# Routing on transposed affinities, with the embedding projection inside it, and a projection stage with early units

### What does this kernel compute?

```python
h += concat(NA_heads, Diff_heads)(rmsnorm(h) @ w_in) @ w_out          # w_in: 1024 x 3072
aff = softmax(rmsnorm(h, g_moe) @ w_router, axis=-1)                   # 2048 tokens x 16 experts
g, idx = lax.top_k(aff.T, 256)                                         # every expert takes its 256 tokens
y = expert_swiglu(xs[idx]) * g;  h += segment_sum(y, idx)
h += sigmoid(rmsnorm(h, g_ple) @ w_ple_gate) * (p @ w_ple_proj)        # p: 2048 x 256
out = rmsnorm(h, g_final)
```

### What does the change do?

In project the 16 tiles are turned with the units of chunk 0 between them from tile 4 on, w_hi and w_lo get three sets (the third lies over the x buffers), and the V chunks are multiplied two at a time with 512 moving columns. In route the affinities are turned so that a partition holds one expert's tokens of two groups of eight tiles, and a matmul with a matrix of equal experts adds the counts; flags for above and equal are ranked in one pass; a slot number is split into a digit of 32 and a digit of 8, each with its own one-hot matrix. route also loads w_ple_proj and p, splits them, and multiplies them in pieces of eight matmuls between the counts, storing the result to the new array pp, 2048 by 1024. gated_ple reads pp instead of p and has two gate accumulators. Most loops of project and all of route are written out.

```diff
+        with nc.sbuf_tensor("pr_xt", [P, GRP, D], F32) as xt:
+            pass
+        w_all = m.sb("w_all", [P, SETS, 2, KB, CW], F32R)
+        w_hi = [w_all[:, SETS - 1 - r, 0, :, :] for r in range(SETS)]
+        w_lo = [w_all[:, SETS - 1 - r, 1, :, :] for r in range(SETS)]
...
+            def load_w(c):
+                b = c % 2
+                col = c if c % HALF_CHUNKS < 4 else c - c % HALF_CHUNKS + 9 - c % HALF_CHUNKS
+                if c >= 2:
+                    sp.wait_ge(wlo_ready, c - 1)
+                sp.dma_start(wst[b][:, :, :], w_v[:, :, col * CW:(col + 1) * CW]).then_inc(w_loaded[b], 16)
...
-            first_apart(pe, TILES // GRP, group)
-            pe.wait_ge(lo_ready, 2 * TILES)
...
-            def tokens(n, b):
-                ws = (w_hi[b], w_lo[b])
-                for u in range(UNITS):
-                    unit(n, u)
-                    for a2 in range(2):
-                        t = 2 * u + a2
-                        mm = products(out[:, u % 4, a2 * CW:(a2 + 1) * CW], lambda a, k: hs[a][:, k, t * P:(t + 1) * P],
-                                      lambda c, k: ws[c][:, k, :])
-                    mm.then_inc(out_ready, 1)
...
+            def feature_half(c, u, first, last):
+                ws = (w_hi[c % SETS], w_lo[c % SETS])
+                ft, tg = split(u)
+                return products(out[:, u % 4, :], lambda a, k: ws[a][:, k, ft * P:(ft + 1) * P],
+                                lambda b, k: hs[b][:, k, tg * BANK:(tg + 1) * BANK], first, last)
+
+            for n in range(GRP):
+                turn(n)
+            pe.wait_ge(wlo_ready, 1)
+            for u in range(UNITS):
+                pe.wait_ge(out_free, u + 1)
+                pe.wait_ge(lo_ready, 2 * GRP * (u // 2 + 1))
+                feature_half(0, u, 0, KB // 2)
+                if u < 6:
+                    turn(GRP + 2 * u)
+                feature_half(0, u, KB // 2, KB).then_inc(out_ready, 1)
+                if u < 6:
+                    turn(GRP + 2 * u + 1)
+
+            for c in range(1, CHUNKS):
+                if c % HALF_CHUNKS < 4:
+                    pe.wait_ge(wlo_ready, c + 1)
+                    for u in range(UNITS):
+                        pe.wait_ge(out_free, c * UNITS + u + 1)
+                        feature_half(c, u, 0, KB).then_inc(out_ready, 1)
+                else:
+                    pe.wait_ge(wlo_ready, (c // HALF_CHUNKS + 1) * HALF_CHUNKS)
+                    r = SETS - 1 - (c - c % HALF_CHUNKS + 5) % SETS
+                    for u in range(UNITS):
+                        t = (c % HALF_CHUNKS - 4) * UNITS + u
+                        pe.wait_ge(out_free, c * UNITS + u + 1)
+                        products(out[:, u % 4, :], lambda a, k: hs[a][:, k, t * P:(t + 1) * P],
+                                 lambda b, k: w_all[:, r:r + 2, b, k, :]).then_inc(out_ready, 1)
...
+            sp.dma_start(w_st[:, :, :], w_ple_proj[0].rearrange("(k p) d -> p k d", p=P)).then_inc(w_loaded, 16)
+
+            def load(n):
+                if n >= 4:
+                    sp.wait_ge(plo_ready, n - 3)
+                sp.dma_start(p_in[n % 4][:, :], p_emb[0, 0, n * P:(n + 1) * P, :]).then_inc(p_loaded[n % 4], 16)
...
+            identity_steps(pool, ident, ident_ready)
+            pool.memset(same[:, :], 0.0).then_inc(same_ready, 1)
+            for k in range(1 - PER_T, PER_T):
+                pool.wait_ge(same_ready, k + PER_T)
+                pool.affine_select(out=same[:, :], in_=same[:, :], compare_op=ALU.not_equal, fill=1.0, base=-k * E,
+                                   pattern=[[1, P]], channel_multiplier=-1).then_inc(same_ready, 1)
...
+            pool.wait_ge(whi_ready, 1)
+            pool.tensor_tensor(w_lo[:, :, :], w_st[:, :, :], w_hi[:, :, :].bitcast(F32), ALU.subtract).then_inc(wlo_ready, 1)
+            low(0)
+            low(1)
...
+            for e in BY_POOL:
+                pool.wait_ge(hot_hi_ready, 1 + e // (E // 2))
+                pool.tensor_tensor(hot_pay[:, e, :, :, :],
+                                   hot_hi[:, e, :, :].unsqueeze(3).to_broadcast([P, TILES, HI, NPAY]),
+                                   payload[:, e, :, :].unsqueeze(2).to_broadcast([P, TILES, HI, NPAY]), ALU.mult
+                                   ).then_inc(hot_pool_ready, 1)
+            low(TILES - 1)
...
+            thresh = kept[:, TRIES:TRIES + 1]
+            for i in range(ROUNDS):
+                own(dve.tensor_tensor(cand[:, :].bitcast(I32), thresh.bitcast(I32).to_broadcast([P, TRIES]), bits[:, :],
+                                      ALU.bitwise_or))
+                for c in range(TRIES):
+                    ins = dve.tensor_scalar(tried[:, :], aff_t[:, :], cand[:, c:c + 1], None, ALU.is_ge, ALU.add,
+                                            accum_out=tried_count[:, c:c + 1])
+                    if c < TRIES - 1:
+                        own(ins)
+                    else:
+                        ins.then_inc(counted, 1)
+                own(dve.tensor_scalar(bits[:, :], bits[:, :], STEP, None, ALU.logical_shift_right))
                 dve.wait_ge(counts_ready, i + 1)
...
+                own(dve.scalar_tensor_tensor(out=kept[:, 0:TRIES], in0=c_ps[:, 0:TRIES], scalar=CAP - 0.5, in1=cand[:, :],
+                                             op0=ALU.is_ge, op1=ALU.mult))
+                own(dve.tensor_reduce(thresh, kept[:, :], AX.X, ALU.max))
...
+            dve.tensor_copy(found[:, :], thresh.to_broadcast([P, P])).then_inc(found_ready, 1)
+            dve.wait_ge(found_turned, 1)
+            lowest = over_tiles(c_ps[:, P:P + E])
+            own(dve.tensor_tensor(flags[:, 0, :, :], aff[:, :, :], lowest, ALU.is_gt))
+            dve.tensor_tensor(flags[:, 1, :, :], aff[:, :, :], lowest, ALU.is_equal).then_inc(flags_ready, 1)
+            dve.memset(tiles_before[:, :, 0, :], 0.0).then_inc(steps, 1)
+            done[0] += 1
+            dve.wait_ge(steps, done[0])
+            dve.wait_ge(sums_ready, 1)
...
+            own(dve.tensor_tensor(slot[:, :, :], rank[:, 1, :, :], over_tiles(need[:, :]), ALU.min))
+            own(dve.tensor_tensor(slot[:, :, :], slot[:, :, :], rank[:, 0, :, :], ALU.add))
+            own(dve.scalar_tensor_tensor(out=slot[:, :, :], in0=slot[:, :, :], scalar=1.0, in1=taken[:, :, :],
...
+            for g in range(E // GROUP):
+                es = slice(g * GROUP, (g + 1) * GROUP)
+                dve.tensor_tensor(hot_lo[:, es, :, :],
+                                  iota_s[:, :].unsqueeze(1).unsqueeze(1).to_broadcast([P, GROUP, TILES, LO]),
+                                  lo_e[:, es, :].unsqueeze(3).to_broadcast([P, GROUP, TILES, LO]), ALU.is_equal
+                                  ).then_inc(hot_lo_ready, 1)
+                for e in range(g * GROUP, (g + 1) * GROUP):
+                    if e not in BY_POOL:
+                        dve.tensor_tensor(hot_pay[:, e, :, :, :],
+                                          hot_hi[:, e, :, :].unsqueeze(3).to_broadcast([P, TILES, HI, NPAY]),
+                                          payload[:, e, :, :].unsqueeze(2).to_broadcast([P, TILES, HI, NPAY]), ALU.mult
+                                          ).then_inc(hot_pay_ready, 1)
+            dve.wait_ge(slots_ready, 1)
+            for q in range(P // LO):
...
+            def turn_p(n):
+                pe.wait_ge(plo_ready, n + 1)
+                if n >= 1:
+                    pe.wait_ge(p_t_ready, n)
+                for part_hl in range(2):
+                    for k in range(PB):
+                        t = pe.transpose(t_ps[:, (part_hl * PB + k) * P:(part_hl * PB + k + 1) * P],
+                                         p_hl[n % 2][:, part_hl, k * P:(k + 1) * P], ident[:, :])
+                t.then_inc(p_turned, 1)
+
+            def project_p(count):
+                for i in range(made[0], min(made[0] + count, TILES * TILE_MMS)):
+                    n, half, j = i // TILE_MMS, i // (TILE_MMS // 2) % 2, i % (TILE_MMS // 2)
+                    k, (a, b) = j // 3, ((0, 0), (0, 1), (1, 0))[j % 3]
+                    if i % TILE_MMS == 0:
+                        pe.wait_ge(p_t_ready, n + 1)
+                        if n + 1 < TILES:
+                            turn_p(n + 1)
+                    if j == 0 and n >= 1:
+                        pe.wait_ge(pp_copied, 2 * n + half - 1)
+                    mm = pe.matmul(pp_ps[:, half, :], p_t[n % 2][:, a, k, :], (w_hi, w_lo)[b][:, k, half * BANK:(half + 1) * BANK],
+                                   start=(j == 0), stop=(j == TILE_MMS // 2 - 1))
+                    if j == TILE_MMS // 2 - 1:
+                        mm.then_inc(pp_ready, 1)
+                made[0] += count
...
+            pe.wait_ge(same_ready, 2 * PER_T)
+            for i in range(ROUNDS):
                 pe.wait_ge(counted, i + 1)
...
+                pe.matmul(c_ps[:, 0:TRIES], same[:, :], tried_count[:, :], start=True, stop=True).then_inc(counts_ready, 1)
+                if i == 0:
```

(182 more changed lines are left out.)

469 lines of the change are left out of this document (212 added, 257 removed).

### Where does the old version spend its time?

How to read it: one execution, slowest core, us unless ns; L and a number is a source line. 1 busy time by engine, 2 the same in 40 slices (tenths; PEclk the granted TensorE clock), 3 DMA queues, 4 the chain that set the end, 5 groups by cost and what they waited for, 6 DMA issues and landing times. The chain is left out here.

```text
span 3494.3 us, 59825 instructions
## 1 busy us (share of the span) xinstructions
PE 3128.6 (90%) x20120; PEld 2772.4 (79%) x20120; DVE 1720.7 (49%) x3199; ACT 1347.3 (39%) x1895; POOL 962.1 (28%) x1030
## 2 busy tenths in 40 slices
PE   6999998699689999995996379999999999995998
PEld 4889888588578888984775269899998999895787
DVE  4111111466477767764444765545555555553444
ACT  4000000477477767772221023444443444342322
POOL 2111110345277777772111230001000110010000
PEclk8999999899899999997997569999999999998999
DMA  4222221533355454433331036666666675664221
GB/s 141 73 72 70 72 72 58 149 112 110 95 159 155 140 151 142 132 113 136 120 120 72 0 132 206 203 205 206 215 200 208 202 230 186 213 204 151 80 81 59
DMA packets 307038, 475.89 MB, mean 136 GB/s; under 512 B 40430, under 2 KB 245230, under 8 KB 296174
## 3 DMA queue, kind: packets, MB, share of 16 engines
q1 hardware_dynamic: 288494, 436.66, 38.1%
q0 software_dynamic: 9216, 33.56, 4.1%
q10 hardware_dynamic: 9216, 4.20, 0.4%
HBM read 388.71 MB, written 85.65 MB: 136 GB/s over the span
## 5 line engine op out<-in xcount | busy, mean ns | idle before, releaser
L1937 DVE TENSOR_TENSOR ex_w_lo<-ex_w_st,ex_w_hi 128x2048 fp32r<-128x2048 f32 x192 | 440.4, 2295 | 346.3 <-ACT ex_w_hi L1884 346.3
L2027 PE MATMUL ex_gu_ps<-ex_xt_hi,ex_w_hi 128*128 128x256 f32 x2048 | 574.4, 280 | 13.2 <-PE ex_y_ps L2049 10.9
L2029 PE MATMUL ex_gu_ps<-ex_xt_hi,ex_w_lo 128*128 128x256 f32 x2048 | 571.4, 279 | 0.0
L2028 PE MATMUL ex_gu_ps<-ex_xt_lo,ex_w_hi 128*128 128x256 f32 x2048 | 571.3, 279 | 0.0
L1884 ACT ACTIVATE ex_w_hi<-ex_w_st 128x2048 fp32r<-128x2048 f32 x192 | 366.9, 1911 | 483.2 <-PE ex_y_ps L2049 175.7
L2027 PEld LDWEIGHTS ex_gu_ps<-ex_xt_hi,ex_w_hi 128*128 128x128 f32 x2048 | 385.0, 188 | 20.0 <-issue 20.0
L2029 PEld LDWEIGHTS ex_gu_ps<-ex_xt_hi,ex_w_lo 128*128 128x128 f32 x2048 | 385.4, 188 | 0.0
L2028 PEld LDWEIGHTS ex_gu_ps<-ex_xt_lo,ex_w_hi 128*128 128x128 f32 x2048 | 384.1, 188 | 0.0
L1119 DVE CUSTOM_DVE_ANT_0 df_probs<-df_s_ps,df_bias,df_nmax 128x512 f32<-128x512 f32 x384 | 272.5, 747 | 123.2 <-PE df_s_ps L1173 79.8
L1868 POOL DMA_INDIRECT h_res<-ex_y,ex_tokens_out x32 | 50.9, 1592 | 989.0 <-DVE ex_y L1963 984.1
L308 DVE COPY pr_stage<-pr_out 128x512 f32<-128x512 f32 x96 | 66.4, 692 | 471.6 <-PE pr_out L346 471.6
(11 more groups left out here) (248 smaller groups left out, 6723.0 us busy)
## 6 DMA issues: line engine op xcount, KB each, us to landing
df_bias<-alibi SPq DMA_DIRECT2D x64, 1024.0 KB, 5.5
ex_w_st<-in_w_gate SPq DMA_DIRECT2D x64, 1024.0 KB, 5.1
ex_w_st<-in_w_up SPq DMA_DIRECT2D x64, 1024.0 KB, 5.1
ex_w_st<-in_w_down SPq DMA_DIRECT2D x64, 1024.0 KB, 5.2
feat_t<-pr_stage SPq DMA_DIRECT2D x64, 256.0 KB, 2.4
pr_wst<-in_w_in SPq DMA_DIRECT2D x14, 1024.0 KB, 6.3
pr_xt<-in_x SPq DMA_DIRECT2D x16, 512.0 KB, 3.9
v_tok<-pr_stage SPq DMA_DIRECT2D x32, 256.0 KB, 2.2
```

Source lines behind the costliest of these rows:

```text
L1937: dve.tensor_tensor(w_lo[r][:, :], w_st[r][:, :], w_hi[r][:, :].bitcast(F32), ALU.subtract).then_inc(wlo_ready, 1)
L2027: pe.matmul(dst, hi[:, k, cols], xt_hi[:, k, :], start=(k == 0), stop=False)
L2028: pe.matmul(dst, hi[:, k, cols], xt_lo[:, k, :], start=False, stop=False)
L2029: mm = pe.matmul(dst, lo[:, k, cols], xt_hi[:, k, :], start=False, stop=(k == KB - 1))
```

### How fast was the old version?

| | us |
|---|---|
| time, median of 3 runs | 3503.12 (3502.78 to 3505.22) |
| the profiled execution | 3496.1, span 3494.3 |
| TensorE matmul busy | 3128.6 (90%), 20120 instructions |
| VectorE busy | 1720.7 (49%), 3199 instructions |
| project, start to last product | 0 to 601 |
| route, search, ranks, slots | 1891 to 2050: 1896, 1963, 1980 and 2049 are the borders |
| gated_ple, first load to the end | 3215 to 3494 |
| mean granted TensorE clock | 0.936 |

### Did it help?

Change in run time: -2.8%.

| | before | after |
|---|---|---|
| time, median of 4 runs | 3503.38 us (3502.78 to 3505.22) | 3408.30 us (3400.96 to 3411.04) |
| ratio to before, 95% interval | | 0.9723 (0.9708 to 0.9739) |
| span of the profiled execution | 3494.3 us | 3407.5 us |

The change made the kernel 95 us faster. That is less than the forecast gain of 133 us, and the time lies above the range of 3340 to 3402 us.

What follows compares the result with a forecast made beforehand. VectorE was taken to limit routing and TensorE the gated embedding. Gains of 40 us (projection), 55 (routing) and 45 (embedding), together 140 off 3503, gave 3365 us; 5 added made 3370 us, range 3340 to 3402 us.

Steps and rivals of the forecast that it cites:

- TensorE is full there, so the removed 192 products and 32 transposes count in full: Gated embedding: 192 products at 0.2155 us save 41 us, transposes 3, fewer starting weights 2, sigmoid costs 1; sum 45.
- p's products hide in routing: Routing: eight projection products, 1.8 us at full clock and 3.4 at half, sit in TensorE's queue between two counts.
- 8 us lost at the start: Routing search: about 8 us of the 23 gained are lost until the constants and the split weight are there.
- a tail of 10 behind the last slot: End of routing: a tail of 10 us in which TensorE works off p's products.
- 2.9 us a round: Routing search: a round falls from 4.46 us to 2.9, over 15 rounds, 23 us gained.
- Early units: Projection: 192 products of chunk 0 laid between the transposes from about 24 us on; about 30 us go.
- wide V products: Projection: 768 wide V products of 512 columns replace 1536 narrow ones, saving about 10 us.
- the vector work per tile allows that: Projection: vector work per tile permits laying chunk 0's products between the transposes, which supports the 30 us saving.
- Routing, forecast 55 us: Routing stage: VectorE is the limit; search, ranking and slot building together gain 55 us.
- 5 for the ranks: Routing: one rank pass less is worth 5 us.
- Slot building: Routing, 1980 to 2049 us: 69 us shrink to about 20 plus a tail of 10.
- slower transitions and a half clock in the early units: Whole kernel: 5 us added to the forecast time for these two effects.

### Why was the prediction wrong?

**The main cause of the gain.** The kernel is 95 us faster by the medians, 87 between the two profiled executions. In these the gain comes from three stages, as forecast: 46 us from routing, 26 from the projection, 23 from the gated embedding, less 8 that the untouched stages took longer. With p's products taken out of routing again the new routing alone was 65 us shorter than the old (191.8 to 126.6). The kernel with only the new projection was 34 us faster than before. With p @ w_ple_proj put back where it was, all else of the change kept, the kernel took 3409.0 us against 3408.3 (ratios 0.9720 and 0.9723): the new routing and the new projection make the gain, and moving p's product makes about 5 us of it by the stages, and none by the medians. What the search, the single rank pass and the two digits are worth each is read from the traces below; no run has one of them alone.

**The step that failed: "TensorE is full there, so the removed 192 products and 32 transposes count in full", 45 us.** TensorE was full before, but a ring of steps of almost the same length stood behind it: a tile's transposes and gate products, its sigmoid, sum, norm and output, the store, the load of the h tile three further on (4.0 us), that tile's square, mean, power and scaling, and its transposes. SyncE issues the load only behind the wait for the output. In the kernel before, the scaled tile was ready only 0.2 to 1.2 us before TensorE took it. The change took 3.0 us a tile out of TensorE; the ring took 29.1 us for two tiles, 15.2 of them outside TensorE, so TensorE waited 21.9 us from the fourth tile on and a tile became 1.0 us shorter instead of 3.0. 22.7 us arrived. With the load of h issued one step earlier these waits were gone, the same stage fell from 300.6 to 272.5 us and the kernel from 3408.3 to 3378.5 us. So 22 us of the missing 38 (133 forecast, 95 measured) are this step. The price was not the error: the forecast took 0.2155 us for a product, which no row shows, 44 us in all with the transposes, and with the early load a tile took 3.03 us less than before the change, 48 us for 16 tiles.

**That p's products hide in routing was half right.** The forecast had 8 us lost at the start and a tail of 10 behind the last slot; VectorE waited 8.4 us for the first count, and the tail was 12.5, so both terms were near. Measured by leaving the products out, they cost 19.5 us: 5.9 in the first round, 2.4 in the second, 12.5 at the end, less about 1 us that the rounds and the rest gained. The further rounds did not grow: the forecast of 2.9 us a round held (2.81 with the products, 2.87 without), and three scans are 0.48 us each plus 0.08 for the accumulator. By the forecast's terms the move would have paid at least 27 us (45 in the embedding less 10 and 8 in routing). It gave 24.2 in the embedding and cost 19.5, 4.7 net, and what failed in that is the 45.

**Early units (products laid between the transposes), forecast 30 us, measured 12.** The first chunk was over 12 us earlier than before, and 16 to 17 us earlier in three other traces with the same projection. The projection gained 25.9 us, of which 10.2 are the wide V products (forecast 10, so this term held) and about 2 a wait between two old loops. Mis-sized was "the vector work per tile allows that": the third unit needs the low part of the eighth tile, which is turned right behind the second unit, so TensorE waits 3.25 us for ScalarE and VectorE, and does so again two units later. In the trace of the change each of these waits was followed by 5 to 6 us of work at 1.2 GHz; in two other traces the first of them was not. With the two transposes of a unit 2 and 3 k blocks earlier the stage fell by 9 to 13 us. The rule of the Trainium skill, TensorE: Matmul & The Clock Gate, "What's actually happening", that the throttled state is the default and that activity releases it, agrees with this trace (granted clock 0.50 after a wait of 3.25 us).

**Routing, forecast 55 us, measured 46.** The forecast's own terms add up to 59 and not to 55 (23 less 8 for the search, 5 for the ranks, and 69 us of slot building that become 30). By the two traces the search gained 14 us (66.6 to 52.3), the ranks 3 (17 to 14), and the stretch from there to the experts' first weight load 28 (71 to 43) where 39 were forecast.

**Slot building, forecast 20 us from hot build to last slot, measured 26.** Three us for the results and the longer tail make up the rest of that miss. From 1941.7 us, when both digits are there, to the last slot product at 1968.0 VectorE is the limit. Its operations take twice their time while GpSimd builds its share; both engines' rows of that stretch in the changed kernel:

```profile
1943.08 11.91 POOL L1709 TENSOR_TENSOR ro_hot_pay<-ro_hot_hi,ro_payload 128x640 bf16<-128x640 bf16 x6 [2.74 <-DVE ro_hot_hi L1834]
...
1951.99 1.88 DVE L1847 TENSOR_TENSOR ro_hot_pay<-ro_hot_hi,ro_payload 128x640 bf16<-128x640 bf16 x1
...
1953.79 2.28 DVE L1841 TENSOR_TENSOR ro_hot_lo<-ro_iota_s,ro_part 128x1024 bf16<-128x1024 bf16 x1
...
1955.99 0.81 DVE L1847 TENSOR_TENSOR ro_hot_pay<-ro_hot_hi,ro_payload 128x640 bf16<-128x640 bf16 x1
1956.72 1.21 DVE L1841 TENSOR_TENSOR ro_hot_lo<-ro_iota_s,ro_part 128x1024 bf16<-128x1024 bf16 x1
```

A hot_lo of 1024 elements takes 2.28 us while GpSimd works and 1.21 after, a hot_pay of 640 takes 1.88 and 0.81. GpSimd made six experts in 11.91 us, which would have been 4.9 us of VectorE's undisturbed time (six times 0.81). VectorE's own eight hot_lo and ten hot_pay took 24.1 us together instead of 17.8 (8 x 1.21 and 10 x 0.81), so by these rows GpSimd's help cost 6.3 us to save 4.9; no run leaves it out. The Trainium skill, SBUF — State Buffer, "Who interferes with whom", says that a VectorE instruction with two SBUF inputs contends with a GpSimd instruction that reads SBUF; this trace agrees, with those numbers.

**Stages that were not touched** took 7.5 us longer in the two profiled executions (attention and mixing 5.3, experts 2.2). The forecast's 5 us for slower transitions and a half clock in the early units covers this in size, not in reason. In differential attention, with the same code, TensorE was at 1.2 GHz for 24.5 us before and for 36.1 us after, and the stage took 608.3 and 617.8 us. What sets the clock there, and whether the new projection has a part in it, stays open: the one trace of the kernel before is of an execution 7 us faster than its median.

### What carries over to other kernels?

A full engine is worth its removed work only down to the next limit in the stage. Before taking work out, look how long each operand of that engine has been ready when the engine takes it (here 0.2 to 1.2 us), and follow the buffers round, over as many tiles as there are between an output and the load that waits for it: such a ring may pass through the full engine itself. Then see in the queue of SyncE whether a load stands behind a wait that it doesn't need. Work that is moved into the idle time of another stage has to be charged there, its first operands and its tail above all, and the two sides subtracted. A software pipeline with a producer right ahead of its consumer can lose twice on TensorE, by the wait and by a half clock behind it, and the second part differs from run to run.

### What was not expected of the hardware?

The V products show a fixed cost for each matmul. 192 of 512 columns took 43.52 us, 226.7 ns each, and 384 of 256 columns took 46.07 us, 120.0 ns each. The two differ by 0.417 ns a column, which is 2.4 GHz, and 13.3 ns are left over in both, for a stream in which each matmul has its own weights. Twice the width halves this cost, 768 times 13.3 ns is 10.2 us. The Trainium skill, TensorE: Matmul & The Clock Gate, "Wait — 56ns, not 53.3ns?", has about 2.5 ns for back-to-back matmuls; for these fp32r matmuls the measured 13.3 ns decides.

A scaling of one x tile on VectorE took 3.63 us instead of 0.74, in the changed projection:

```profile
74.93 0.74 DVE L305 TENSOR_SCALAR pr_xt<-pr_xt,pr_rs 128x1024 f32<-128x1024 f32 x1
...
78.59 3.63 DVE L305 TENSOR_SCALAR pr_xt<-pr_xt,pr_rs 128x1024 f32<-128x1024 f32 x1
```

GpSimd multiplied the weights of chunk 1 by the gain from 78.08 to 81.68 us, and VectorE's instruction that had begun at 78.59 ended 0.5 us behind it. TensorE waited 0.33 us for the scaled tile and 1.99 us for the low parts that followed.
